# A two-layer hybrid encoder trunk: an eleventh weight buffer, later constants, and one turn of modulation columns moved

## The diff under test

It has three parts.

1. `merged` and `kT`, two buffers of their own before, move into one new buffer `extra3` of 4096 words in each partition, which takes expert pieces once `out1` has been read. Smaller things that lay in `kT` during the visits (`silu_g`, `he`, `heT`, one target of values that nobody reads) and two small temporaries move into `gate`. The zero-padded one-hot rows `condw` and `unit_row` are 37 columns wide and not 63.
2. The fetches of the constants, masks and positions are issued behind the sixth weight piece (`in1`) and not behind the fifth.
3. In the last layer `colC` is computed ahead of `places` and not behind it.

```diff
-EXTRA = 3
+EXTRA = 4
@@ place_fetches
             free[RING + 2] = (read_at[(l, "gC0")] + 0.6, (l, "CV3"))
+            free[RING + 3] = (read_at[(l, "out1")], (l, "out1"))
@@ layer_units
-               ("places", 3), ("colC", 2)])
+            + ([("places", 3), ("colC", 2)] if l + 1 < DEPTH else [("colC", 2), ("places", 3)]))
@@ buffers
+        extra3 = sb("extra3", [P, SLOT])
-        kT = sb("kT", [P, AH, S])
-        merged = sb("merged", [P, KD, S])
-        condw = sb("condw", [P, KD, 63])
+        condw = sb("condw", [P, KD, 32 + LAST_ROW])
+        merged = words(extra3, KD * S).rearrange("p (k t) -> p k t", k=KD)
+        kT = words(extra3, AH * S, KD * S).rearrange("p (k t) -> p k t", k=AH)
-        silu_g = words(kT, FF)
-        he = words(kT, FF, FF)
-        heT = words(kT, FB * P, 2 * FF).rearrange("p (f s) -> p f s", f=FB)
+        silu_g = words(gate, FF, 640)
+        he = words(gate, FF, 1792)
+        heT = words(gate, FB * P).rearrange("p (f s) -> p f s", f=FB)
@@ SyncE
-                if n == 4:
+                if n == 5:
                     sp.dma_start(consts[:], a["constants"]).then_inc(ev("consts_loaded"), 16)
                     sp.dma_start(levelmask[:], a["level_masks"]).then_inc(ev("consts_loaded"), 16)
                     sp.dma_start(posi[:], a["positions"]).then_inc(ev("consts_loaded"), 16)
@@ TensorE
                 add_partitions(bank(l, "adaC"), 0, late_sums, len(batch) == 2).then_inc(full_of(l, "adaC"), 1)
+                if l + 1 == DEPTH:
+                    ada_columns(l, "colC", "adaC", len(batch), 64)
                 dst = claim(l, "places")
                 pe.wait_ge(ev("experts_chosen"), l + 1)
...
-                ada_columns(l, "colC", "adaC", len(batch), P if l + 1 < DEPTH else 64)
+                if l + 1 < DEPTH:
+                    ada_columns(l, "colC", "adaC", len(batch))
```

More of the change, by code:

```diff
@@ L136 @@
 ADA_INNER = [item for batch in BATCHES.values() for item in batch if item not in WEIGHED and (item != batch[-1] or item[0])]
+LAST_ROW = max(len(batch) for batch in BATCHES.values()) - 1
 GROUPS4 = [(hg, t) for t in range(TT) for hg in range(2)]
@@ L155, in layer_units @@
             + attention_units("B", "A", 0) + attention_units("C", "B", 1)
-            + [("brC0", 2), ("brC1", 0), ("rbias", 3), ("out0", 1), ("out1", 2), ("rrows", 3), ("xt0", 0), ("xt1", 1), ("logits", 3), ("adaC", 4),
-               ("places", 3), ("colC", 2)])
+            + [("brC0", 2), ("brC1", 0), ("rbias", 3), ("out0", 1), ("out1", 2), ("rrows", 3), ("xt0", 0), ("xt1", 1), ("logits", 3), ("adaC", 4)]
+            + ([("places", 3), ("colC", 2)] if l + 1 < DEPTH else [("colC", 2), ("places", 3)]))
 UNITS = [((l, name), area) for l in range(DEPTH) for name, area in layer_units(l)]
@@ L271, in trunk @@
         ones = sb("ones", [P, P])
-        unit_row = sb("unit_row", [P, 63])
+        unit_row = sb("unit_row", [P, 32 + LAST_ROW])
         levelmask = sb("levelmask", [P, 7, P], U8)
@@ L279, in trunk @@
         posi = sb("posi", [P, TT], I32)
-        posf = sb("posf", [P, TT])
         top8 = sb("top8", [P, 8])
         lb = sb("lb", [P, 2, 2, AH])
-        lbtmp = sb("lbtmp", [P, 6, AH])
-        condw = sb("condw", [P, KD, 63])
+        condw = sb("condw", [P, KD, 32 + LAST_ROW])
         cond = sb("cond", [P, KD])
@@ L349, in trunk @@
         state = words(gate, 3 * AH * P).rearrange("p (c h d) -> p c h d", c=3, h=AH)
+        lbtmp = words(gate, 6 * AH).rearrange("p (i h) -> p i h", h=AH)
+        posf = words(gate, TT, 6 * AH)
         xtok = words(hT, TT * D).rearrange("p (t d) -> p t d", t=TT)
@@ L355, in trunk @@
         late_sums = words(hT, 1024).rearrange("p (i n) -> p i n", i=2)
-        unread = [words(kT, D), words(qT, D)]
+        unread = [words(gate, D, 1024), words(qT, D)]
         rt = words(gate, 8 * TT * NE).rearrange("p (i n) -> p i n", i=8)
@@ L406, in buffer @@
         def buffer(s):
-            return ring[:, s, :] if s < RING else (extra0, extra1, extra2)[s - RING][:]
+            return ring[:, s, :] if s < RING else (extra0, extra1, extra2, extra3)[s - RING][:]
         def slot3(item, k):
@@ L493, in _ @@
             gp.wait_ge(ev("unit_set"), 1)
-            gp.memset(unit_row[:, 31:32], 1.0).then_inc(ev("unit_set"), 1)
+            gp.memset(unit_row[:, LAST_ROW:LAST_ROW + 1], 1.0).then_inc(ev("unit_set"), 1)
             for l in range(1, DEPTH):
@@ L529, in one_row @@
                     for j in range(4):
-                        m = mm(dst[32 * j:32 * j + 32, 0:512], condw[:, 2 * j + k, 31 - row:63 - row], w[:, 2 * j + k, :],
+                        m = mm(dst[32 * j:32 * j + 32, 0:512], condw[:, 2 * j + k, LAST_ROW - row:LAST_ROW + 32 - row], w[:, 2 * j + k, :],
                                start=row == lo and k == 0, stop=True, skip_group_check=True)
@@ L542, in add_partitions @@
                     row = 2 * pair + j
-                    m = mm(dst[32 * j:32 * j + 32, 0:512], unit_row[:, 31 - row:63 - row], sums[:, j, :], start=first, stop=True,
+                    m = mm(dst[32 * j:32 * j + 32, 0:512], unit_row[:, LAST_ROW - row:LAST_ROW + 32 - row], sums[:, j, :], start=first, stop=True,
                            skip_group_check=True)
@@ L1144, in _ @@
             dv.wait_ge(ev("condw_zeroed"), 1)
-            V.tensor_copy(condw[:, :, 31:32], cond[:].unsqueeze(2)).then_inc(ev("cond_ready"), 1)
+            V.tensor_copy(condw[:, :, LAST_ROW:LAST_ROW + 1], cond[:].unsqueeze(2)).then_inc(ev("cond_ready"), 1)
             dv.wait_ge(ev("lb_exp"), 1)
```

## What the kernel has to compute

```python
for l in range(DEPTH):                                   # 2 layers
    mod = cond @ w_ada[l] + b_ada[l]                     # cond = silu(c); 1024 x 6144 weights
    shift1, scale1, gate1, shift2, scale2, gate2 = jnp.split(mod[:, None, :], 6, axis=-1)
    h = rms_norm(x, norm_attn_g[l]) * (1.0 + scale1) + shift1
    x = x + gate1 * mixer_block(h, ...)                  # three mixers, one input projection, gates, w_out
    h = rms_norm(x, norm_ffn_g[l]) * (1.0 + scale2) + shift2
    x = x + gate2 * moe_ffn(h, ...)                      # router, 8 groups of 4 experts, top 2
return rms_norm(x, final_norm_g)
```

## The kernel as it stood

| what | value |
|---|---|
| time, median of 3 runs | 1137.15 us (1133.5 to 1137.22) |
| the profiled execution's own time | 1136.22 us |
| its span | 1134.2 us |
| PE busy | 1024.2 us (90%) |
| DVE busy, ACT busy | 483.0 us (43%), 303.2 us (27%) |
| HBM read over the span | 330.70 MB, mean 293 GB/s |
| one fetch of a weight piece | 2048.0 KB |
| chain that ended last | PE 72%, DMA 22%, ACT 2%, DVE 2%, issue 1% |
| the largest of its DMA lines | in_w_down 11.2%, in_w_gu 7.8%, in_w_in 2.9% |

### Profiler output for the unedited kernel

How to read it: one execution, slowest core, us unless ns; L and a number is a source line. 1 busy time by engine, 2 the same in 40 slices (tenths; PEclk the granted TensorE clock), 3 DMA queues, 4 the chain that set the end, 5 groups by cost and what they waited for, 6 DMA issues and landing times.

```text
span 1134.2 us, 14750 instructions
## 1 busy us (share of the span) xinstructions
PE 1024.2 (90%) x6008; PEld 689.3 (61%) x6008; DVE 483.0 (43%) x1109; ACT 303.2 (27%) x565; POOL 2.9 (0%) x10
## 2 busy tenths in 40 slices
PE   5899999999999999879979999999999979877765
PEld 3655658888886555335457555788888755433333
DVE  2134587436353343223231447865373444222223
ACT  3232221352403332223232211333331133221212
POOL 0000000000000000000000000000000000000000
PEclk9999999999999999889989999999999989988998
DMA  9882544664657999999995223557285469999993
GB/s 379 356 325 83 203 157 171 245 255 158 283 214 326 425 431 425 426 430 427 427 428 224 107 117 149 223 223 296 84 359 215 185 270 429 426 430 426 427 428 139
DMA packets 24252, 332.62 MB, mean 293 GB/s; under 512 B 2817, under 2 KB 3073, under 8 KB 4225
## 3 DMA queue, kind: packets, MB, share of 16 engines
q1 hardware_dynamic: 24192, 331.76, 71.3%
HBM read 330.70 MB, written 1.05 MB: 293 GB/s over the span
## 4 chain that ended last, share of the span: by engine, by line
PE 72%; DMA 22%; ACT 2%; DVE 2%; issue 1%; SPq 0%; DVEq 0%
PE pair L562 16%; PE pair L618 13%; DMA ring<-in_w_down 11%; DMA ring<-in_w_gu 8%; PE pair L708 7%; PE pair L873 7%; PE pair L839 4%; PE pair L584 3%; PE pair L891 3%; PE pair L901 3%; DMA ring<-in_w_in 3%; PE pair L812 2%; PE pair L781 2%; PE pair L627 2%; PE pair L739 1%; PE pair L721 1%
## 5 line engine op out<-in xcount | busy, mean ns | idle before, releaser
L562 PE MATMUL pair<-hT,ring 128*128 128x256 f32 x832 | 182.0, 380 | 0.0
L562 PEld LDWEIGHTS pair<-hT,ring 128*128 128x128 f32 x832 | 157.6, 190 | 23.5 <-issue 2.4
L618 PE MATMUL pair<-ring,hT 128*128 128x512 f32 (+1 forms) x384 | 152.6, 554 | 3.1 <-DVE gate L1303 3.1
L873 PE MATMUL pair<-ring,qT 128*32 128x512 f32 x768 | 98.1, 649 | 32.6 <-DMA ring<-in_w_gu 32.6
L618 PEld LDWEIGHTS pair<-ring,hT 128*128 128x128 f32 x384 | 71.0, 192 | 74.4 <-issue 74.3
L839 PEld LDWEIGHTS pair<-gate,hT 128*128 128x128 f32 x640 | 77.4, 198 | 18.5 <-issue 18.5
L839 PE MATMUL pair<-gate,hT 128*128 128x128 f32 x640 | 82.7, 285 | 0.9 <-issue 0.9
L873 PEld LDWEIGHTS pair<-ring,qT 128*32 128x32 f32 x768 | 23.9, 114 | 97.0 <-issue 63.4
L1556 DVE SCALAR_TENSOR_TENSOR xT<-pair,mod,xT 128x256 f32<-128x256 f32 x144 | 59.7, 477 | 22.9 <-PE pair L901 21.7
L1547 DVE TENSOR_TENSOR kT<-pair,kT 128x256 f32<-128x256 f32 x18 | 7.6, 425 | 138.9 <-ACT kT L1107 138.9
L901 PE MATMUL pair<-gate,bT 128*128 128x256 f32 x288 | 66.6, 384 | 0.0
(11 more groups left out here) (288 smaller groups left out, 1220.6 us busy)
## 6 DMA issues: line engine op xcount, KB each, us to landing
ring<-in_w_gu SPq DMA_DIRECT2D x43, 2048.0 KB, 30.0
ring<-in_w_ada SPq DMA_DIRECT2D x24, 2048.0 KB, 7.7
ring<-in_w_down SPq DMA_DIRECT2D x23, 2048.0 KB, 32.3
extra<-in_w_gu SPq DMA_DIRECT2D x21, 2048.0 KB, 24.6
ring<-in_w_in SPq DMA_DIRECT2D x14, 2048.0 KB, 32.0
ring<-in_w_gates SPq DMA_DIRECT2D x12, 2048.0 KB, 8.2
extra<-in_w_down SPq DMA_DIRECT2D x9, 2048.0 KB, 21.8
ring<-in_w_branch SPq DMA_DIRECT2D x6, 2048.0 KB, 7.3
```

What stands on the lines that cost most here:

```text
L562: m = mm(dst[:, j * S:(j + 1) * S], w[:, k, j * P:(j + 1) * P], rhs[:, k, :], start=k == 0, stop=k == KD - 1)
L618: m = mm(dst[:, 512 * t:512 * t + n], hT[:, k, t * P:t * P + P], w[:, k, :], start=k == 0, stop=k == KD - 1)
L873: m = mm(psum[1][CAP * e:CAP * e + CAP, 0:512], hg[:, k, CAP * e:CAP * e + CAP], w[:, k % 2, e, :], start=k == 0, stop=k == KD - 1)
```

## Measured

New time over old: 0.9931, so faster.

| | before | after |
|---|---|---|
| median of 15 runs | 1137.15 us (1133.5 to 1140.65) | 1130.28 us (1123.83 to 1132.95) |
| ratio | 1 | 0.9931 (95%: 0.9918 to 0.9945), so 7.8 us less (6.3 to 9.3) |
| the profiled execution's own time | 1136.22 us | 1123.83 us |
| its span | 1134.2 us | 1121.8 us |

The profiled execution after is the shortest of its fifteen.

The account below looks back on a forecast made before the run. Both layers were taken to end on the stream of expert pieces at 428 GB/s, shortened only by an earlier start or more behind it. 4.9 + 1.5 + 1.0 = 7.4 us gave 1129.8 us, range 1126.0 to 1134.5.

Parts of the forecast that it names:

- one weight piece more in layer 1: Layer 1, 918 to 924 us, where nothing moves: the eleventh buffer, open after out1, takes one piece more, 4.9 us off the drain.
- an earlier start: Start of the kernel, which waits for in1 until 39.7 us: 0.64 MB of constants and masks pass behind it, 1.5 us.
- an earlier gather: Layer 1, first visit: with colC in the wait for the router's choice, the gather and first reading start 1.0 us earlier.
- Layer 0 gives nothing: Layer 0 behind out1: DMA share already 0.99 from 352 us, no gap to fill, so the eleventh buffer gives nothing.
- this should stay: From in1 up to layer 0's stream: the chain is TensorE work, so the 1.5 us gained at the start should stay.
- The way to the other side: In-order queue, both layers: one fetch in each waits for a later reader, 9.8 us come back, time 1139.6 us.

## Afterwards

### Why the prediction held, and which term was loose

The time fell by 7.8 us by the ratio (6.3 to 9.3), and from 1137.15 to 1130.28 us in the medians. The forecast was 7.4 us, to 1129.8 us: 4.9 us for one weight piece more in layer 1, 1.5 us for an earlier start, 1.0 us for an earlier gather.

**The main cause is one expert piece more that is loaded in a pause of the transfers in layer 1.** The forecast read from the profile that both layers end on a stream of 2 MB pieces at 428 GB/s, that in layer 1 all ten slots were full and nothing moved from 918 to 924 us, and that a slot opening at the end of `out1` lets one piece of 4.9 us move ahead of the drain. The pause was about 10 us long before and about 4 us after: the piece fills 4.9 us of it, and the earlier gather ends it sooner. From the first fetch that a visit frees to the last landing layer 1 took 190.7 us before and 185.5 us after. In the changed kernel with the eleventh buffer kept off the weights it took 190.6 us, and that kernel was only 3.2 us (1.1 to 5.1) faster than the one before. Two kernels that use the buffer in layer 1, timed in the same comparison (one uses it in layer 1 only, the other has the columns of the modulation put back behind the places), were 9.4 and 9.5 us faster, which is 6.3 us more. The changed kernel itself was 7.8 and 7.6 us faster in its two comparisons, 4.6 and 4.4 us more. The 5.2 us of the traces lie between, within the width of these intervals.

**Layer 0 gives nothing: held.** The forecast argued that its transfers are busy right behind `out1`, with no pause to fill. From `out1` to the last piece layer 0 took 221.0 us before, 220.7 us after, and 220.7 us with the buffer used in layer 1 only. In eight traces it was 220.7 to 221.2 us, with the buffer or without.

**The gather 1.0 us earlier: held as to mechanism and size.** The forecast moved the turning of the modulation into columns into a wait of TensorE, so that the gather of the first visit need not stand behind it. On the chain the gather stood 12.9 us behind the last addition of `out1` before and 12.0 us after; with the columns put back alone it stood at 12.9 us. That is 0.9 us. The first fetch that a visit frees came 20.2 to 20.3 us behind that addition in the three traces with the columns behind and 19.3 to 19.9 us in the five with them ahead, so 0.3 to 1.0 us of it reached the stream. No comparison of times resolves it.

**The first weights 1.5 us earlier, kept to the end: the loose term.** The constants (0.64 MB) pass behind the weight piece `in1`, and the forecast took the time of their transfer as the gain. `in1` was read 1.7 us earlier in the first pair of traces. That "this should stay" failed, because the stage behind it does not take a fixed time. In eight traces, one of each kernel and two of the changed one, the time from the reading of `in1` to the end of that stage follows the wait ahead of it:

| kernel | waited for in1, us | in1 read | clock granted in the next 8 us | stage ended | took |
|---|---|---|---|---|---|
| the kernel before | 4.43 | 39.74 | 0.80 | 63.15 | 23.4 |
| changed, constants back | 4.14 | 40.70 | 0.50 | 66.79 | 26.1 |
| changed, no eleventh slot | 2.99 | 38.34 | 0.58 | 63.56 | 25.2 |
| before, constants later | 2.83 | 38.21 | 0.59 | 63.43 | 25.2 |
| changed, second trace | 2.25 | 38.38 | 1.00 | 60.26 | 21.9 |
| changed, columns back | 2.19 | 38.86 | 1.00 | 60.74 | 21.9 |
| changed, first trace | 1.58 | 38.08 | 1.00 | 59.96 | 21.9 |
| changed, slot in layer 1 only | 1.20 | 38.12 | 1.00 | 60.00 | 21.9 |

After the four longer waits TensorE's clock was granted at 0.50, its level of 1.2 GHz, in all or part of the next 8 us; after the four shorter ones it was 1.00 all through, which is 2.4 GHz. "TensorE: Matmul & The Clock Gate" of the Trainium skill, in its part on the clock gate, says that an idle TensorE loses half its clock; the four longer waits agree. So an earlier `in1` can be worth more than its own 1.5 us, or nothing. The difference is kept: the additions behind `out1` of layer 1 began at 904.1 to 904.9 us in the four traces with the longer waits and at 897.9 to 900.7 us in the four others, a part of which is due to the clock further on. The order of the constants does not decide the wait alone. TensorE comes free at 35.3 to 35.4 us in the three traces with a clock of 0.84 or more from 23 to 32 us, and at 36.1 to 36.9 us in the five with 0.65 to 0.81, so a low clock there makes the wait shorter. Two kernels with the later constants still waited 2.8 and 3.0 us. Timed, the later constants gave 3.3 us (1.6 to 5.0) alone in the kernel before, and taking them back cost 2.0 us by ratios in the changed one. The forecast's 1.5 us lies at the low end. Whether the true mean is 1.5 or 3 us was not settled. With this term open, part of the agreement between 7.4 and 7.8 us is luck.

**The way to the other side, a fetch that waits for a later reader in the in-order queue, did not occur.** A piece late in each layer would have been 9.8 us; layer 0's time from `out1` to its last piece is unchanged, and layer 1's is shorter.

The span of the first profile after is 12.4 us under the one before, and 4.3 us of that came where only the granted clock differed. Of these 1.5 us lie behind `in1`, where the shorter wait may have a part. The other 2.8 us come and go without the change: near 155 us the 32 matmuls of `in3` stood at 15.68 us on the chain before and at 13.99 us after, but at 15.64 us in the changed kernel with the slot in layer 1 only, where the slot's use differs from the changed kernel's only behind 346 us; at the start of layer 1 `in0` took 16.79 us before and 15.72 us after, but 16.69 us in the second profile of the same changed kernel. That profile spans 1124.1 us.

### What to carry to other kernels

Where a stage drains a stream at full rate, one buffer more is worth one piece only if the transfers pause between the moment it opens and the first buffer that the consumer frees; look for a stretch with 0 GB/s there, and count per stage (5 us in layer 1 here, 0 in layer 0). The gain is capped by the pause: after this change about 4 us of it were left, from 914 to 918 us, so by this estimate a twelfth buffer could give no more than that by this route; it was not tried. Compare two traces by the lengths between fixed points of the chain and not by their spans: the stream's length was 190.4 to 190.7 us in three traces without the slot and 185.5 to 185.9 us in four with it, while two profiles of one and the same kernel spanned 1121.8 and 1124.1 us. A fifth trace with the slot, used in layer 1 only, was off with 186.9 us, and why was not found.

### What the runs showed of the hardware

One core's loads from HBM into its buffers ran at 427 to 428 GB/s on average over 200 us on end in layer 0 (362 to 562 us) and over 160 us in layer 1 (930 to 1090 us), in all eight traces. "DMA: Bandwidth & Descriptors" of the Trainium skill, under "Where 436 GB/s comes from", gives 435 GB/s for the ports on the side of the buffers and about 358 GB/s as each core's half of its stack of HBM, which it says is what binds a transfer between HBM and the buffers; with one core running, the measurement is near the first and above the second.

TensorE's clock fell around the end of a wait, and the work behind it paid. Behind the waits of 2.83 and 2.99 us, which ended at 38.21 and 38.34 us, it was granted at 0.89 from 38 to 40 us and at 0.50 from 40 to 42 us: it fell only when the matmuls had begun again. In two traces of kernels that differ in the order of the constants alone, with the same granted clock of 0.68 from 23 to 32 us, TensorE waited 1.58 us and then had the full clock, or waited 4.14 us and then ran at 0.50; the same matmuls took 21.9 us and 26.1 us. All eight traces show such a split (1.20 to 2.25 us of wait and 21.9 us, 2.83 to 4.43 us and 23.4 to 26.1 us), and no run varied that wait alone.
